# Half of the last down-projection chunk in quarters of 256 tokens: a Trainium2 kernel and one change to it

## The chip, the cores and the metric

The kernel runs on the 8 cores of one Trainium2 chip. Each core has its own engines: PE (TensorE, matrix products), DVE (VectorE), ACT (ScalarE), POOL (GpSimd), and SP (SyncE), which here only issues transfers. Each engine works through its own instruction list in order and waits on semaphores for the others. The cores don't talk to each other: each does 1024 of the 8192 tokens. The metric is the device time of the slowest core. Before the change it is 1507.72 us, the median of 3 runs (1507.36 to 1509.26).

## The reference

One block of a streaming encoder, for x of 4 x 2048 tokens x 2048 channels:

```
h = RMSNorm(x);  P = h @ W_in              # B_a, C_a, v_a, v_b, g_a, g_b
y_a = (B_a * conv3(C_a * v_a)) @ W_a_out
y_b = scale * group_linear(trailing_mean(v_b) - v_b)
x = x + (sigmoid(g_a) * y_a + sigmoid(g_b) * y_b) @ W_o
x = x + (silu(h2 @ W_gate) * (h2 @ W_up)) @ W_down      # h2 = RMSNorm(x)
out = RMSNorm(x)                           # x * rsqrt(mean(x*x) + 1e-6) * final_g
```

The feed-forward width is 5632, 44 blocks of 128. What matters here is the very end: the last part of the product with W_down, its addition to x, and the final RMSNorm, which needs the sum of squares over all 2048 channels of a token before the first value of that token can be written.

## The kernel before

Channels lie on the 128 partitions, tokens along the free dimension. x is held as 16 channel blocks (b) of 128 x 1024 tokens, in two halves (h) of 512 tokens: `x1v[:, h, b, :]`, float32. The 44 feed-forward blocks are done in chunks of 4, 8, 8, 8, 8, 8. Most products run as a seven-product (Strassen-like) scheme over both halves (line 416), but the last chunk's down projection ("dl") runs plainly, one half after the other, so that the final norm of half 0 can run beside the matmuls of half 1.

The order of the work is the order of the Python code in `program()`: it is run once per engine, and each engine emits only its own instructions, in that order. `em.op` adds the waits: a reader waits for the last writers of a resource, a writer for its readers too. Nothing reorders an engine's list.

The tail, line by line:

- `dl_mm(h, b, B, 0, 8)` (line 1251): 8 matmuls of 128x128 by 128x512 bf16 into one bank of PSUM. The list `rot` gives the bank; over most of the tail six banks go round, so PE may be six groups ahead of DVE.
- `dl_post(h, b, B)`: DVE adds the bank to x (`addx`, line 397); ACT squares the result into one of two buffers `tE` (line 407); POOL adds the square to the running sum `SF[:, h]` (line 397), but for the last block, whose square stays in `tE`.
- `fin_rstd(h, i)`: PE multiplies the sum, and then the last square, by a matrix of ones (line 566; a float32 matmul shows as two passes in the trace), which sums over partitions and spreads the sum over them. Then ACT does Ln and Exp in place in bank 6 + h (the factor rsqrt), and copies it to `SF[:, h]` in SBUF (line 400).
- `final(h, b, eng)`: either DVE alone multiplies x by final_g and the factor out of PSUM (line 403), or ACT multiplies by final_g (line 407) and POOL by the factor out of SBUF (line 397). Behind it SP issues the store of that block, 256 KB with 2 KB to a row (line 410).

Half 0's 16 blocks come first. Then, for each block of half 1: matmuls, at b = 1 `fin_rstd(0)`, then `dl_post`, and one `final` of half 0. After the last block come `fin_rstd(1)` and all 16 `final` of half 1, five of which go by ACT and POOL. In half 1 POOL has 14 adds and the multiplications of half 0 given to it.

Of the kernel before, what the change touches and what calls it, by code (L numbers as in the profile page):

```python
# [237 lines left out]
def build_nc():  # L238
# [10 lines left out]
    out_v = out_d.rearrange("p (h b t) -> p h b t", h=2, b=NB)  # L249

    with ExitStack() as es:  # L251
# [4 lines left out]
        prm = sb("prm", [128, 128], F32)  # L256
# [16 lines left out]
        em = Emitter(nc)  # L273
# [9 lines left out]
        s_o = [dsem() for _ in range(2 * NB)]  # L283
# [26 lines left out]
        x1v = fa(0, 2 * XT).rearrange("p (h b t) -> p h b t", h=2, b=NB)  # L310
# [20 lines left out]
        tE = [fa(TB + 6 * p + 4, 512) for p in range(2)]  # L331
# [7 lines left out]
        SF = fa(120, 1024).rearrange("p (h t) -> p h t", h=2)  # L339
        hTh = halo[:, :].rearrange("p (k t) -> p k t", t=16)  # L340
        PW = lambda c: prm[:, c:c + 1]
        G1, G2, GF = 80, 96, 112

        def bank(b):
            return ps[:, b * 512:(b + 1) * 512]

        res = em.resource
        R = {nm: res(nm) for nm in ["prm", "ones", "pos", "cnt", "inv", "tmp16", "hc16", "halo", "xh", "sqh", "rh",
                                    "P1", "P2", "bu", "warm"]}
        r_pl = [res("pl%d" % i) for i in range(2)]  # L350
        r_bank = [res("bank%d" % i, True) for i in range(8)]
# [17 lines left out]
        r_tE = [res("tE%d" % i) for i in range(2)]  # L369
# [4 lines left out]
        r_x1 = [[res("x1_%d_%d" % (h, b)) for b in range(NB)] for h in range(2)]  # L374
# [11 lines left out]
        def actv(slot, op):  # L386
            return ba(120 + 7 * slot + AO[op], 512)

        def program():
# [6 lines left out]
            def tt(out, a, b, op, reads, writes, eng="dve"):  # L396
                em.op(eng, lambda e: e.tensor_tensor(out=out, in0=a, in1=b, op=op), reads, writes)  # L397
# [4 lines left out]
            def stt(out, a, s, b, op0, op1, reads, writes, eng="dve"):  # L402
                em.op(eng, lambda e: e.scalar_tensor_tensor(out=out, in0=a, scalar=s, in1=b, op0=op0, op1=op1), reads,  # L403
                      writes)

            def func(out, a, f, reads, writes, **kw):
                em.op("act", lambda e: e.activation(out=out, in_=a, func=f, **kw), reads, writes)  # L407

            def spdma(out, a, reads, writes, sem):
                em.op("sp", lambda e: e.dma_start(out=out, in_=a), reads, writes, sem=sem, inc=16)  # L410
# [51 lines left out]
            sqc = {"n": 0}  # L462
# [102 lines left out]
            def ones_mm(out, rhs, start, stop, reads, writes):  # L565
                em.op("pe", lambda e: e.matmul(out, ones[:, :], rhs, start=start, stop=stop, skip_group_check=True),  # L566
                      [R["ones"]] + reads, writes)
# [382 lines left out]
            pend = None  # L950
            for n in range(16, 32):
# [24 lines left out]
                pend = mix_parts(j, par)  # L976
# [262 lines left out]
            def dlw(b):  # L1239
                u = b // 4  # L1240
                kb, rr = (RAW[rsl(ND + u)], list(rawq(ND + u).values())) if u < 3 else (PCS[0], [r_dl])
                return ba(kb, 4096).rearrange("p (b f d) -> p b f d", b=4, f=8)[:, b % 4], rr

            def dl_mm(h, b, B, f0, f1):
                w, rr = dlw(b)

                def f(e):
                    ins = None
                    for k in range(f0, f1):
                        op = ("1" if k % 2 == 0 else "2") + str(h + 1)  # L1250
                        ins = e.matmul(bank(B), w[:, k, :], actv(slots[k // 2], op), start=(k == 0), stop=(k == 7),  # L1251
                                       skip_group_check=True)
                    return ins
                rd = [r_act[slots[k // 2]][("1" if k % 2 == 0 else "2") + str(h + 1)] for k in range(f0, f1)]
                em.op("pe", f, rr + rd, [r_bank[B]])

            def dl_post(h, b, B):
                addx(h, b, bank(B), [r_bank[B]])()
                if b == 0:
                    func(SF[:, h, :], x1v[:, h, b, :], AF.Square, [r_x1[h][b]], [r_SF[h]])  # L1260
                    return
                i = sqc["n"] % 2
                sqc["n"] += 1
                func(tE[i], x1v[:, h, b, :], AF.Square, [r_x1[h][b]], [r_tE[i]])
                if b < NB - 1:
                    tt(SF[:, h, :], SF[:, h, :], tE[i], ALU.add, [r_SF[h], r_tE[i]], [r_SF[h]], "pool")
                return i

            def fin_rstd(h, i):
                ones_mm(bank(6 + h), SF[:, h, :], True, False, [r_SF[h]], [r_bank[6 + h]])  # L1270
                ones_mm(bank(6 + h), tE[i], False, True, [r_tE[i]], [r_bank[6 + h]])
                rstd(bank(6 + h), bank(6 + h), [r_bank[6 + h]], [r_bank[6 + h]])
                acopy(SF[:, h, :], bank(6 + h), [r_bank[6 + h]], [r_SF[h]])

            def final(h, b, eng):
                v, rr = x1v[:, h, b, :], [r_x1[h][b]]
                if eng == "pool":
                    func(v, v, AF.Copy, rr + [R["prm"]], rr, scale=PW(GF + b))
                    tt(v, v, SF[:, h, :], ALU.mult, rr + [r_SF[h]], rr, "pool")
                else:  # L1280
                    stt(v, v, PW(GF + b), bank(6 + h), ALU.mult, ALU.mult, rr + [r_bank[6 + h], R["prm"]], rr)
                o = h * NB + b
                spdma(out_v[:, h, b, :], v, rr, [r_out[o]], s_o[o])

            own = [3 * par, 3 * par + 1, 3 * par + 2]
            oth = [3 - 3 * par + q for q in range(3)]
            rot = oth + [6, 7] + [(own + oth)[q % 6] for q in range(2 * NB - 5)]
# [1 line left out]
                dl_mm(0, b, rot[b], 0, 6)  # L1289
            for go in carry:  # L1290
                go()
            pend = None
            lasti = None
            for b in range(NB):
                B = rot[b]
                dl_mm(0, b, B, 6 if b < 5 else 0, 8)
                lasti = dl_post(0, b, B)
            for b in range(NB):
                B = rot[NB + b]
                dl_mm(1, b, B, 0, 8)  # L1300
                if b == 1:
                    fin_rstd(0, lasti)
                i1 = dl_post(1, b, B)
                if b >= 2:
                    final(0, b - 2, "pool" if b % 4 == 1 else "dve")
            final(0, NB - 2, "dve")
            fin_rstd(1, i1)
            final(0, NB - 1, "pool")
            for b in range(NB):
                final(1, b, "pool" if b % 3 == 2 else "dve")  # L1310
            em.wait_tokens("sp", [t for r_ in r_out for t in r_.w])

        @block.sync
# [66 lines left out]
```

How the kernel before makes its waits and increments, by code:

```python
    def wait_tokens(self, engname, toks):  # L183
        if self.cur != engname:
            return
        need = {}
        for (s, v) in toks:
            if need.get(s, 0) < v:
                need[s] = v
        for s, v in need.items():
            if self.waited.get(s, 0) >= v:
                continue
            self.eng.wait_ge(s.h, v)
            self.waited[s] = v
# [13 lines left out]
    def op(self, engname, fn, reads=(), writes=(), sem=None, inc=1):  # L208
        toks = []
        own = self.engsem.get(engname)
        for r in reads:
            toks += r.w
            if r.psum:
                toks += [t for t in r.r if t[0] is not own]
        for w in writes:
            toks += w.w + w.r + w.pr
        if engname == "pe":
            toks = [t for t in toks if t[0] is not own]
        self.wait_tokens(engname, toks)
        ins = fn(self.eng) if self.cur == engname else None
        s = sem if sem is not None else self.engsem[engname]
        s.count += inc
        if ins is not None:
            ins.then_inc(s.h, inc)
        tok = (s, s.count)
        for r in reads:
            r.r.append(tok)
        for w in writes:
            if w.r:
                w.pr = w.r
                w.r = []
                w.w = [tok]
            else:
                w.w.append(tok)
        return tok
```

## Time and profile before

| | us |
|---|---|
| median of 3 runs | 1507.72 |
| the profiled execution's own time | 1508.08 |
| its span on the slowest core (core 4) | 1506.5 |
| spans of the 8 cores | 1499.8 to 1506.5 |
| PE busy | 1445.9 (96%) |
| DVE busy | 1071.3 (71%) |
| last matmul of the down projection, until the end of the span | 25.6 |

All times below are microseconds from the start of core 4's span. The own time of the execution is 1.58 us more than the span. The page's shares are means over the whole run; the change lies in the last 55 us, so that stretch must be read by itself: there the matmuls of the down projection end at 1480.9, and everything behind that is sums, the factor, the final multiplications and the stores.

### The profile page before, as it was taken

To read this page: it belongs to the slowest core of one execution; us is meant where nothing else is said; L and a number is where in the kernel's file an instruction comes from. 1 tells how busy PE (TensorE), PEld (TensorE's weight loads), DVE (VectorE), ACT (ScalarE), POOL (GpSimd) and SP (SyncE) were. 2 spreads that over 40 slices of the span, in tenths; PEclk is the share of its full clock that TensorE was granted. 3 is DMA by queue.
4 is the path that set the end of the run, shared out by engine and by line. 5 is a ranking of instruction groups with operands and counts; after the bars stand their busy time and mean duration, and the time that the engine had idled before them with its cause. 6 is when DMAs were issued, how large, how long until landed. Compare 5 with 4: busy or idle time off the path is not lost.

```text
span 1506.5 us, 19996 instructions; the slowest of 8 cores (1499.8 to 1506.5 us)
## 1 busy us (share of the span) xinstructions
PE 1445.9 (96%) x6885; PEld 650.0 (43%) x6885; DVE 1071.3 (71%) x1665; ACT 290.6 (19%) x475; POOL 276.4 (18%) x288
## 2 busy tenths in 40 slices
PE   8999999899999999999999999999999999999993
PEld 3444444344444444444444344434443444444441
DVE  2767887766676778766777887788778876886454
ACT  3611011121122123330011111111111111111143
POOL 0210000000000026730000320032003200320065
PEclk9999999999999999999999999999999999999997
DMA  9745435366556577554455455545554555455525
GB/s 235 146 72 85 84 56 78 53 86 94 79 82 90 86 194 170 84 82 76 75 90 91 76 81 90 90 75 81 91 91 74 81 90 92 77 81 90 89 58 202
DMA packets 26162, 143.04 MB, mean 95 GB/s; under 512 B 3024, under 2 KB 3280, under 8 KB 11472
## 3 DMA queue, kind: packets, MB, share of 16 engines
q0 software_dynamic: 17568, 116.40, 49.9%
q1 hardware_dynamic: 8496, 25.37, 5.1%
q8 instruction: 56, 0.92, 0.2%
q14 instruction: 42, 0.34, 0.1%
HBM read 249.77 MB, written 8.39 MB: 171 GB/s over the span
## 4 chain that ended last, share of the span: by engine, by line
PE 89%; issue 3%; DVE 3%; POOL 2%; DMA 1%; ACT 1%; POOLq 0%; DVEq 0%; SPq 0%; ACTq 0%
PE ps L416 74%; PE ps L619 9%; DVE arena L397 3%; PE ps L1251 2%; PE ps L1166 2%; PE ps L566 2%; POOL arena L397 2%; DMA arena<-x_t 1%; PE ps L590 1%; ACT arena L407 0%; DVE arena L403 0%; ACT ps L407 0%; PE ps L549 0%; ACT L407 0%; POOLq L251 0%
## 5 line engine op out<-in xcount | busy, mean ns | idle before, releaser
L416 PE MATMUL ps<-arena 128*128 128x512 bf16 x5360 | 1173.3, 381 | 30.1 <-DVE arena L397 28.7
L416 PEld LDWEIGHTS ps<-arena 128*128 128x128 bf16 x5360 | 522.1, 98 | 677.6 <-issue 65.1
L397 DVE TENSOR_TENSOR arena<-ps,arena 128x512 f32<-128x512 f32 (+2 forms) x660 | 451.6, 699 | 274.5 <-PE ps L416 196.6
L397 DVE TENSOR_TENSOR arena<-arena 128x1024 bf16<-128x1024 bf16 (+6 forms) x713 | 480.1, 708 | 18.6 <-ACT arena L407 6.0
L397 POOL TENSOR_TENSOR arena<-arena 128x512 f32<-128x512 f32 (+1 forms) x162 | 210.9, 1315 | 224.6 <-DVE arena L397 164.1
L437 POOL DMA_DIRECT2D arena<-wpack x105 | 56.9, 542 | 821.6 <-PE ps L416 547.3
L400 ACT COPY arena<-ps 128x512 f32<-128x512 f32 (+1 forms) x134 | 74.0, 560 | 438.1 <-PE ps L416 348.5
L619 PE MATMUL ps<-arena 128*128 128x512 bf16 x640 | 140.2, 379 | 2.7 <-POOL arena L397 2.2
L407 ACT ACTIVATE arena<-arena 128x512 f32<-128x512 f32 (+1 forms) x139 | 86.0, 625 | 246.1 <-DVE arena L397 203.2
L397 DVE TENSOR_TENSOR arena<-arena,ps 128x512 f32<-128x512 f32 x106 | 72.6, 684 | 69.4 <-PE ps L416 69.3
L619 PEld LDWEIGHTS ps<-arena 128*128 128x128 bf16 x640 | 62.1, 98 | 79.5 <-issue 6.7
L407 ACT ACTIVATE arena<-arena,prm 128x512 f32<-128x512 f32 (+2 forms) x95 | 70.5, 754 | 99.6 <-DVE arena L397 87.8
L403 DVE SCALAR_TENSOR_TENSOR arena<-arena,prm,ps 128x512 bf16<-128x512 f32 (+1 forms) x71 | 48.4, 741 | 34.4 <-ACT ps L407 27.4
L407 ACT ACTIVATE arena<-ps 128x512 f32<-128x512 f32 x50 | 29.7, 596 | 207.1 <-PE ps L416 185.6
L1251 PE MATMUL ps<-arena 128*128 128x512 bf16 x256 | 55.6, 379 | 0.0
L407 ACT ACTIVATE arena<-ps,prm 128x512 f32<-128x512 f32 x32 | 22.0, 687 | 162.5 <-PE ps L416 101.4
L446 POOL DMA_DIRECT2D arena<-wpack x16 | 8.5, 529 | 173.9 <-PE ps L416 173.9
L1251 PEld LDWEIGHTS ps<-arena 128*128 128x128 bf16 x256 | 25.0, 98 | 30.5 <-issue 0.6
L566 PE MATMUL ps<-arena,ones 128*128 128x512 f32 (+1 forms) x58 | 28.8, 626 | 6.4 <-POOL arena L397 3.4
L1166 PE MATMUL ps<-arena 128*128 128x512 bf16 x128 | 27.8, 379 | 0.0
L403 DVE SCALAR_TENSOR_TENSOR arena<-arena,prm 128x1024 f32<-128x1024 f32 (+1 forms) x20 | 21.2, 1069 | 9.2 <-ACT arena L407 8.3
L403 DVE SCALAR_TENSOR_TENSOR arena<-ps,prm,arena 128x512 f32<-128x512 f32 x32 | 23.8, 743 | 0.0
(28 smaller groups left out, 110.7 us busy)
## 6 DMA issues: line engine op xcount, KB each, us to landing
arena<-wpack POOLq DMA_DIRECT2D x106, 1024.0 KB, 9.6
arena<-x_t SPq DMA_DIRECT2D x8, 1024.0 KB, 15.2
arena<-x_t SPq DMA_DIRECT2D x16, 512.0 KB, 14.2
out<-arena SPq DMA_DIRECT2D x32, 256.0 KB, 3.2
arena<-wpack POOLq DMA_DIRECT2D x16, 320.0 KB, 4.9
arena<-x_t SPq DMA_DIRECT2D x1, 128.0 KB, 2.6
prm<-sparams SPq DMA_DIRECT2D x1, 64.0 KB, 2.7
pos_sb<-pos SPq DMA_DIRECT2D x1, 8.0 KB, 11.9
```

Source lines behind the costliest of these rows:

```text
L397: em.op(eng, lambda e: e.tensor_tensor(out=out, in0=a, in1=b, op=op), reads, writes)
L400: em.op("act", lambda e: e.copy(out=out, in_=a), reads, writes)
L403: em.op(eng, lambda e: e.scalar_tensor_tensor(out=out, in0=a, scalar=s, in1=b, op0=op0, op1=op1), reads, writes)
L407: em.op("act", lambda e: e.activation(out=out, in_=a, func=f, **kw), reads, writes)
L416: ins = e.matmul(out, lhs(k), rhs(k), start=(start and k == 0), stop=(k == n - 1), skip_group_check=True)
L437: em.op("pool", lambda e: e.dma_start(out=ba(RAW[rsl(n)], sz), in_=wpack[:, off:off + sz]), writes=list(rawq(n).values()), sem=s_slot[rsl( ...
L446: em.op("pool", lambda e: e.dma_start(out=exb[j % 2], in_=wpack[:, off:off + sz]), writes=[r_ex[j % 2]], sem=s_ex[j % 2], inc=16)
L566: em.op("pe", lambda e: e.matmul(out, ones[:, :], rhs, start=start, stop=stop, skip_group_check=True), [R["ones"]] + reads, writes)
L590: ins = e.matmul(bank(B)[:, o + 16 * n_:o + 16 * n_ + 16], w[:, k % 8, :], hTh[:, k, :], start=(k == 0), stop=(k == 15))
L619: ins = e.matmul(bank(B), q[w + ("1" if k < 8 else "2")][:, k % 8, :], mv(k), start=(k == 0), stop=(k == 15), skip_group_check=True)
L1166: ins = e.matmul(bank(B + h), w[:, e_, k % 2, g, k // 2, :], actv(slots[k // 2], "%d%d" % (k % 2 + 1, h + 1)), start=(k == 0), stop=(k == ...
L1251: ins = e.matmul(bank(B), w[:, k, :], actv(slots[k // 2], op), start=(k == 0), stop=(k == 7), skip_group_check=True)
```

## The change

Half 0 is as before. Half 1's 512 tokens are now done in two quarters (q) of 256 tokens:

- `q_mm(q, p, B)`: for the channel blocks 2p and 2p + 1, 8 matmuls each of 128x128 by 128x256, side by side in one bank. So there are 16 groups of 16 short matmuls in place of 16 groups of 8 long ones, and every weight block is loaded twice.
- `q_post`: DVE adds the bank to two blocks of x at once; ACT squares them into a 512-wide buffer. The square of p = 0 goes straight into the sum `SQ[q]`. For p = 1 to 6 the sum is made by POOL in quarter 0 and by DVE in quarter 1. The square of p = 7 stays in `tE`.
- `q_rstd`: four float32 matmuls with ones, 256 wide, into half q of bank 7; Ln and Exp there; and Exp once more into SBUF for POOL (in place of the copy).
- `q_final`: as `final`, but 256 wide, and one store for two blocks, 256 KB with 1 KB to a row.

Half 0's finals now come two per group, one by DVE and one by ACT and POOL. `q_rstd(0)` stands at the second group of quarter 1, and quarter 0's blocks 0 to 11 are finished beside quarter 1's groups. Its blocks 12 to 15 and all of quarter 1 come after `q_rstd(1)`.

```diff
+            def q_mm(q, p, B):
+                def f(e):
+                    for i in range(2):
+                        w, _ = dlw(2 * p + i)
+                        for k in range(8):
...
+                            ins = e.matmul(bank(B)[:, 256 * i:256 * i + 256], w[:, k, :],
+                                           actv(slots[k // 2], op)[:, 256 * q:256 * q + 256], start=(k == 0),
...
+            def q_post(q, p, B, eng):
+                b = 2 * p
+                v, rr = pair(b, q), [r_xq[q][b], r_xq[q][b + 1]]
+                tt(v, two(bank(B)), v, ALU.add, [r_bank[B]] + rr, rr)
+                if p == 0:
+                    func(two(SQ[q]), v, AF.Square, rr, [r_SQ[q]])
+                    return
+                i = sqc["n"] % 2
+                sqc["n"] += 1
+                func(two(tE[i]), v, AF.Square, rr, [r_tE[i]])
+                if p < 7:
+                    tt(SQ[q], SQ[q], tE[i], ALU.add, [r_SQ[q], r_tE[i]], [r_SQ[q]], eng)
+                return i
+
+            def q_rstd(q, i):
+                o = bank(7)[:, 256 * q:256 * q + 256]
+                for n_, (src, rs) in enumerate(((SQ[q], r_SQ[q]), (tE[i], r_tE[i]))):
+                    for hf_ in range(2):
+                        ones_mm(o, src[:, 256 * hf_:256 * hf_ + 256], n_ + hf_ == 0, n_ + hf_ == 2, [rs], [r_bank[7]])
+                func(o, o, AF.Ln, [r_bank[7]], [r_bank[7]], scale=1.0 / D, bias=EPS)
+                func(rq_[q], o, AF.Exp, [r_bank[7]], [r_SQ[q]], scale=-0.5)
+                func(o, o, AF.Exp, [r_bank[7]], [r_bank[7]], scale=-0.5)
+
+            def q_final(q, b, eng):
...
+                if b % 2:
+                    o = NB + 8 * q + b // 2
+                    v2, r2 = pair(b - 1, q), [r_xq[q][b - 1], r_xq[q][b]]
+                    spdma(out_v[:, 1, b - 1:b + 1, 256 * q:256 * q + 256], v2, r2, [r_out[o]], s_o[o])
...
+            for q in range(2):
+                for p in range(8):
+                    B = rot[nb]
+                    nb += 1
+                    q_mm(q, p, B)
+                    if q == 0 and p == 1:
+                        fin_rstd(0, lasti)
+                    if q == 1 and p == 1:
+                        q_rstd(0, iq[0])
+                    iq[q] = q_post(q, p, B, "dve" if q else "pool")
+                    if q == 0 and p >= 2 or q == 1 and p < 2:
+                        m = 8 * q + p - 2
+                        final(0, 2 * m, "dve")
+                        final(0, 2 * m + 1, "pool")
+                    if q == 1 and p >= 2:
+                        q_final(0, 2 * p - 4, "pool")
+                        q_final(0, 2 * p - 3, "dve")
+            q_rstd(1, iq[1])
+            for b in range(12, NB):
+                q_final(0, b, "pool" if b % 2 else "dve")
             for b in range(NB):
-                B = rot[NB + b]
-                dl_mm(1, b, B, 0, 8)
-                if b == 1:
-                    fin_rstd(0, lasti)
-                i1 = dl_post(1, b, B)
-                if b >= 2:
-                    final(0, b - 2, "pool" if b % 4 == 1 else "dve")
-            final(0, NB - 2, "dve")
-            fin_rstd(1, i1)
-            final(0, NB - 1, "pool")
-            for b in range(NB):
-                final(1, b, "pool" if b % 3 == 2 else "dve")
+                q_final(1, b, "pool" if b % 3 == 2 else "dve")
```

Three places in the engines' lists. The waits name semaphores: sm1 counts ACT's instructions, sm2 DVE's, sm3 PE's, sm4 POOL's.

DVE, the last blocks of half 1 and the start of the last finals, before (the 512-wide adds out of `ps` are `addx`, the L403 rows are finals):

```order
L403 SCALAR_TENSOR_TENSOR arena<-arena,prm,ps 128x512 [waits sm2]
L397 TENSOR_TENSOR arena<-ps,arena 128x512 [waits sm3] x2
L403 SCALAR_TENSOR_TENSOR arena<-arena,prm,ps 128x512 [waits sm2]
L397 TENSOR_TENSOR arena<-ps,arena 128x512 [waits sm3]
L403 SCALAR_TENSOR_TENSOR arena<-arena,prm,ps 128x512 [waits sm2] x2
L403 SCALAR_TENSOR_TENSOR arena<-arena,prm,ps 128x512 [waits sm2,sm1]
L403 SCALAR_TENSOR_TENSOR arena<-arena,prm,ps 128x512 [waits sm2] x10
```

And after the change, the last groups of quarter 1 and the start of the last finals:

```order
L397 TENSOR_TENSOR arena<-ps,arena 128x2x256 [waits sm3]
L397 TENSOR_TENSOR arena<-arena 128x512 [waits sm2,sm1]
L403 SCALAR_TENSOR_TENSOR arena<-arena,prm,ps 128x256
L397 TENSOR_TENSOR arena<-ps,arena 128x2x256 [waits sm3]
L397 TENSOR_TENSOR arena<-arena 128x512 [waits sm2,sm1]
L403 SCALAR_TENSOR_TENSOR arena<-arena,prm,ps 128x256
L397 TENSOR_TENSOR arena<-ps,arena 128x2x256 [waits sm3]
L403 SCALAR_TENSOR_TENSOR arena<-arena,prm,ps 128x256
L403 SCALAR_TENSOR_TENSOR arena<-arena,prm,ps 128x256 [waits sm1]
L403 SCALAR_TENSOR_TENSOR arena<-arena,prm,ps 128x256 x9
```

The sum's additions (arena<-arena) have moved onto DVE, each right behind the addition to x and with a wait for ACT between them.

PE, around `q_rstd(0)` and at the end, after the change (before, the ones matmuls of half 0 stand behind the second group of half 1, and those of half 1 at the end, with nothing between):

```order
L1297 MATMUL ps<-arena 128x256 [waits sm2]
L1297 MATMUL ps<-arena 128x256 x15
L566 MATMUL ps<-arena,ones 128x256 [waits sm4]
L566 MATMUL ps<-arena,ones 128x256
L566 MATMUL ps<-arena,ones 128x256 [waits sm1]
L566 MATMUL ps<-arena,ones 128x256
L1297 MATMUL ps<-arena 128x256 [waits sm2]
L1297 MATMUL ps<-arena 128x256 x15
```

A set of ones matmuls that waits for POOL now stands in the middle of PE's list, with six groups of down-projection matmuls behind it.

The stores on SP and POOL's work, as the difference between the two lists:

```order
-L397 TENSOR_TENSOR arena<-arena 128x512 x37
+L397 TENSOR_TENSOR arena<-arena 128x512 x28
+L397 TENSOR_TENSOR arena<-arena 128x256 x13
```

```order
-L410 DMA out<-arena 128x512 x32
+L410 DMA out<-arena 128x512 x16
+L410 DMA out<-arena 128x2x256 x16
```

POOL loses nine 512-wide instructions and gains thirteen 256-wide ones. The number of stores is the same; half of them now have rows of half the length.

## Rows read from the trace of the kernel before

**Rows 1.** The page: its head.

```profile
span 1506.5 us, 19996 instructions; the slowest of 8 cores (1499.8 to 1506.5 us)
```

**Rows 2.** Timeline of PE, 1448 to 1490: start, us, instruction, [idle before, releaser].

```profile
1454.87 1.88 PE L566 MATMUL ps<-arena,ones 128*128 128x512 f32 x4
1456.58 24.34 PE L1251 MATMUL ps<-arena 128*128 128x512 bf16 x112
1484.32 2.54 PE L566 MATMUL ps<-arena,ones 128*128 128x512 f32 x4 [3.40 <-POOL arena L397]
```

**Rows 3.** Chain that ended last, 1480 to 1508: start, us, what.

```profile
1484.32 2.56 PE ps L566 x4
...
1486.96 0.59 ACT ps L407
...
1487.63 0.59 ACT ps L407
...
1488.35 0.58 ACT arena L400
```

**Rows 4.** Timeline of POOL, 1450 to 1508.

```profile
1460.78 1.27 POOL L397 TENSOR_TENSOR arena<-arena 128x512 f32<-128x512 f32 x1 [7.17 <-ACT arena L407]
1462.25 1.28 POOL L397 TENSOR_TENSOR arena<-arena 128x512 f32<-128x512 f32 x1 [0.20 <-POOL arena L397]
...
1489.70 7.41 POOL L397 TENSOR_TENSOR arena<-arena 128x512 f32<-128x512 f32 x6 [5.53 <-ACT arena L407]
```

**Rows 5.** Timeline of DVE, 1450 to 1508.

```profile
1453.41 0.69 DVE L397 TENSOR_TENSOR arena<-ps,arena 128x512 f32<-128x512 f32 x1 [1.03 <-PE ps L1251]
1455.14 0.69 DVE L397 TENSOR_TENSOR arena<-ps,arena 128x512 f32<-128x512 f32 x1 [1.03 <-PE ps L1251]
...
1489.04 7.33 DVE L403 SCALAR_TENSOR_TENSOR arena<-arena,prm,ps 128x512 f32<-128x512 f32 x11 [6.01 <-ACT arena L400]
```

**Rows 6.** Timeline of all engines near 80: an addition within SBUF on DVE.

```profile
80.07 0.69 DVE L397 TENSOR_TENSOR arena<-arena 128x512 f32<-128x512 f32 x1
80.68 0.74 DVE L403 SCALAR_TENSOR_TENSOR arena<-arena,prm,ps 128x512 bf16<-128x512 f32 x1
```

**Rows 7.** Timeline of ACT, 1450 to 1508.

```profile
1454.20 0.63 ACT L407 ACTIVATE arena<-arena 128x512 f32<-128x512 f32 x1 [0.98 <-DVE arena L397]
...
1460.00 1.15 ACT L407 ACTIVATE arena<-arena 128x512 f32<-128x512 f32 x2
...
1488.84 3.78 ACT L407 ACTIVATE arena<-arena,prm 128x512 f32<-128x512 f32 x6
```

**Rows 8.** Groups by line and form: the 256-wide instructions; busy us, mean ns.

```profile
L397 DVE TENSOR_TENSOR arena<-arena,prm 128x256 f32<-128x256 f32 x1 | 0.4, 425 | 0.0
L407 ACT ACTIVATE arena<-arena 128x256 f32<-128x256 f32 x1 | 0.4, 417 | 0.0
```

**Rows 9.** Timeline of SP, 1490 to 1508: the last stores.

```profile
1491.06 10.93 SPq L410 DMA_DIRECT2D out<-arena  x17
```

**Rows 10.** Stretches: us, busy (x) of PE PEld DVE ACT POOL, granted clock, DMA share, GB/s.

```profile
1492.00:1503.00 11.00, 0.00 (x0) 0.00 (x0) 4.37 (x7) 0.61 (x2) 5.11 (x5) 0.50 1.04 348
```

**Rows 11.** The page, DMA issues: count, KB each, median us to landing.

```profile
out<-arena SPq DMA_DIRECT2D x32, 256.0 KB, 3.2
...
arena<-x_t SPq DMA_DIRECT2D x1, 128.0 KB, 2.6
```

**Rows 12.** Timeline of PE, 43 to 46: short matmuls, each with its own weights.

```profile
43.85 0.96 PE L590 MATMUL ps<-halo,arena 128*128 128x16 bf16 x32
```

**Rows 13.** Timeline of PE, 525 to 550: a pause of PE.

```profile
539.81 10.48 PE L416 MATMUL ps<-arena 128*128 128x512 bf16 x40 [1.97 <-DVE arena L397]
```

**Rows 14.** Stretches around pauses of PE, columns as in Rows 10.

```profile
536.00:540.00 4.00, 2.03 (x10) 0.76 (x9) 3.11 (x7) 0.00 (x0) 0.00 (x0) 1.00 0.98 164
540.10:543.40 3.30, 3.30 (x10) 1.07 (x9) 2.11 (x5) 0.14 (x1) 0.00 (x0) 0.50 0.98 181
...
1485.60:1506.50 20.90, 1.26 (x2) 0.00 (x0) 7.33 (x11) 5.43 (x9) 7.41 (x6) 0.50 0.70 233
```

More of the change, by code:

```diff
@@ L1283, in final @@
                 spdma(out_v[:, h, b, :], v, rr, [r_out[o]], s_o[o])
+            r_SQ = [res("SQ%d" % q) for q in range(2)]
+            SQ = [SF[:, 1, :], fa(124, 512)]
+            rq_ = [SF[:, 1, 0:256], fa(124, 256)]
+            em.hand(r_SQ, list(r_act[0].values()))
+            def q_mm(q, p, B):
+                def f(e):
+                    ins = None
+                    for i in range(2):
+                        w, _ = dlw(2 * p + i)
+                        for k in range(8):
+                            op = ("1" if k % 2 == 0 else "2") + "2"
+                            ins = e.matmul(bank(B)[:, 256 * i:256 * i + 256], w[:, k, :],
+                                           actv(slots[k // 2], op)[:, 256 * q:256 * q + 256], start=(k == 0),
+                                           stop=(k == 7), skip_group_check=True)
+                    return ins
+                rd = [r_act[slots[k]][o] for k in range(4) for o in ("12", "22")]
+                em.op("pe", f, dlw(2 * p)[1] + rd, [r_bank[B]])
@@ new lines, in pair, with two @@
+            def pair(b, q):
+                return x1v[:, 1, b:b + 2, 256 * q:256 * q + 256]
+            def two(ap):
+                return ap.rearrange("p (b t) -> p b t", b=2)
+            def q_post(q, p, B, eng):
[11 more added lines that the diff above has]
+                return i
@@ new lines, in q_final @@
+            def q_final(q, b, eng):
+                v, rr = x1v[:, 1, b, 256 * q:256 * q + 256], [r_xq[q][b]]
+                if eng == "pool":
+                    func(v, v, AF.Copy, rr + [R["prm"]], rr, scale=PW(GF + b))
+                    tt(v, v, rq_[q], ALU.mult, rr + [r_SQ[q]], rr, "pool")
+                else:
+                    stt(v, v, PW(GF + b), bank(7)[:, 256 * q:256 * q + 256], ALU.mult, ALU.mult,
+                        rr + [r_bank[7], R["prm"]], rr)
+                if b % 2:
+                    o = NB + 8 * q + b // 2
+                    v2, r2 = pair(b - 1, q), [r_xq[q][b - 1], r_xq[q][b]]
+                    spdma(out_v[:, 1, b - 1:b + 1, 256 * q:256 * q + 256], v2, r2, [r_out[o]], s_o[o])
@@ L1291, in program @@
                 go()
-            pend = None
             lasti = None
@@ L1297, in program @@
                 lasti = dl_post(0, b, B)
-            for b in range(NB):
-                B = rot[NB + b]
-                dl_mm(1, b, B, 0, 8)
-                if b == 1:
-                    fin_rstd(0, lasti)
-                i1 = dl_post(1, b, B)
-                if b >= 2:
-                    final(0, b - 2, "pool" if b % 4 == 1 else "dve")
-            final(0, NB - 2, "dve")
-            fin_rstd(1, i1)
-            final(0, NB - 1, "pool")
-            for b in range(NB):
-                final(1, b, "pool" if b % 3 == 2 else "dve")
+            r_xq = [[res("xq%d_%d" % (q, b)) for b in range(NB)] for q in range(2)]
+            for q in range(2):
+                for b in range(NB):
+                    em.hand(r_xq[q][b], [r_x1[1][b]])
+                    r_xq[q][b].w = list(r_x1[1][b].w)
+            nb = NB
+            iq = [None, None]
+            for q in range(2):
+                for p in range(8):
[17 more added lines that the diff above has]
+                q_final(0, b, "pool" if b % 2 else "dve")
+            for b in range(NB):
+                q_final(1, b, "pool" if b % 3 == 2 else "dve")
             em.wait_tokens("sp", [t for r_ in r_out for t in r_.w])
```

## The prediction

> **What bounds the kernel now.** The page's head comes first: the slowest core's span is 1506.5 [rows 1], while the whole execution took 1508.08. The timeline of PE comes next. The down projection's matmuls follow each other without a pause at (24.34 - 0.38) / 111 = 0.216 us each until 1480.92, with the half-0 ones matmuls between them for 1456.58 - 1454.87 = 1.71 us; then PE stands idle for 3.40 us waiting for POOL, and only then sums half 1 [rows 2]. So up to 1480.92 PE is the bound, and the last 25.6 us are a serial tail. The chain of waits and the lists of POOL, DVE and SP split it: POOL's backlog of adds to 1484.32 (3.4), ones matmuls 2.56, Ln, Exp and the copy to 1488.93 (2.0) [rows 3]; DVE starts its finals at 1489.04 [rows 5]; SP's first store of the last lot waits for POOL's first multiplication, 1489.70 + 1.27, and starts at 1491.06 [rows 4, 9]. From there 17 stores of 262 kB, 4.46 MB, go out. The reader should see that neither DVE (done at 1496.4) nor POOL (1497.1) ends the span, but the transfers: in 1492 to 1503 they run at 348 GB/s with the DMA engines fully busy [rows 10]. 4.46 MB at 348 GB/s is 12.8 us; from the first issue to the end of the span are 15.44 us; so 2.6 us are start and end.
>
> **The change part by part, on the clock of that execution.** Half 0 ends as before, its last group at 1454.87 - 16 x 0.216 = 1451.42.
>
> Matmuls. 256 of 256 columns replace 128 of 512. The trace has no 256-wide one. Half of 0.216 is 0.108; from below that is the floor. From above: a 16-column matmul with a weight load of its own comes every 0.96 / 32 = 0.030 us at most [rows 12], so if none of a weight load were hidden the pitch would be 0.137, 7.4 us more in all. At 512 columns the load is hidden wholly, and 0.030 is well under 0.108, so I take 0.109: a group of 16 takes 1.75, against 1.73 for a long group of 8.
>
> The Trainium skill ("TensorE: Matmul & The Clock Gate", section "Back-to-back issue gap") speaks against halving the columns: in a stream of weight load and matmul the spacing is set by both, and 128 columns cost 81 ns there, not 56. By that rule, as an estimate, 256 columns would cost some 0.132, and it is a rival below. The short matmuls of this trace do not show such a surplus beyond 0.030 for the pair.
>
> POOL in quarter 0. Its first add (p = 1) still waits for the factor of half 0 on ACT and starts at 1460.78, the next at 1462.25 [rows 4]. Before add 6 come four multiplications of half 0 in between (p = 2 to 5), so add 6 is the eighth instruction behind the one at 1462.25. At a pitch of (7.41 - 1.27) / 5 = 1.23 [rows 4] it ends at 1462.25 + 8 x 1.23 + 1.27 = 1473.4. PE reaches the ones matmuls of quarter 0 at 1451.42 + 2 x 1.75 + 1.71 + 8 x 1.75 = 1470.6, finds the sum unfinished and stands 2.9 us, to 1473.5. That is a new wait in the middle of PE's list, and the six groups of quarter 1 are queued behind it. The ones matmuls themselves (the same columns as before in smaller pieces) take 1.88 [rows 2] to 1475.4. PE then ends its last group at 1473.5 + 1.71 + 6 x 1.75 = 1485.7, 4.8 later than before.
>
> DVE in quarter 1 is the larger new wait. ACT has `q_rstd(0)` ahead of the square of p = 1. A 256-wide ACT instruction on PSUM is the 512-wide one (0.59, [rows 3]) less the difference of the forms on SBUF, 0.63 - 0.417 [rows 7, 8]: 0.38. With 0.08 between dependent ones, Ln starts at 1475.46, the last Exp at 1476.38, the square behind it, pipelined, at 1476.7. It ends at 1477.3; DVE has been held in its add since 1471.6, does it at 1477.4, the next final 0.61 later [rows 6] and p = 2's addition to x at 1478.0 + 0.66 = 1478.7. From then on each group costs DVE: addition to x 0.69, handover to ACT 0.10 (1454.10 to 1454.20, [rows 5, 7]), square 0.63, handover back 0.10 (1488.93 to 1489.04, [rows 3, 5]), add to the sum 0.61 until the next starts [rows 6], quarter final 0.39 ((7.33 - 0.74) / 10 = 0.66 for 512 columns [rows 5], less 256 columns' 0.69 - 0.425 [rows 5, 8]). That is 2.52 per group against 1.75 on PE. DVE stands idle through the square because its own next instruction needs it. PE is not held, since six banks are ahead, but DVE takes p = 7 at 1478.7 + 5 x 2.52 = 1491.3. Before, DVE took its last block 0.1 us after PE had ended. Five groups times 0.77 is 3.9 us lost here, beside the late start.
>
> The factor of quarter 1. The ones matmuls write bank 7, which the final of block 11 reads; it ends at 1491.3 + 0.61 + 0.47 = 1492.35, the square of p = 7 a little earlier. PE starts at 1492.5 (0.14 after the release, as POOL's end at 1484.18 to 1484.32). It has then been idle for 6.8 us, and the granted clock will be down: in before it fell at the end of the tail, to 0.50, 1.2 GHz [rows 14]. At half clock 1.88 becomes 3.76: 1496.25. Ln, Exp, Exp start every 0.46 behind 1496.33, so the last at 1497.25; ACT's copy of block 13, 0.50, ends at 1498.0; POOL needs 0.11 and 0.64 (half of 1.27; up to 1.27 if its cost were all fixed): 1498.8. SP issues at 1498.9. Before: 1491.06. So the chain to the first late store is 7.8 us longer.
>
> The stores give that back in part. Behind this point are 10 stores (four blocks of quarter 0 make two, quarter 1 eight) in place of 17. DVE's 13 finals at 0.39 and POOL's 7 at 0.62 outrun them. 2.62 MB at 348 GB/s are 7.5 us, plus the same 2.6 for start and end: 10.2, 5.3 less than before. Rows of 1 KB in place of 2 KB: nothing if bytes are the limit, double (7.5 us more) if each packet costs the same whatever its size. The one load with 1 KB rows, 128 KB, lands in 2.6 us, a store of 256 KB in 3.2 [rows 11]; near the lower end I take 0.3. The Trainium skill ("DMA: Bandwidth & Descriptors", section "Where 436 GB/s comes from") gives the HBM side, about 358 GB/s a core, as the limit of such transfers. The 348 here agree, and by that rule the 0.3 would be zero.
>
> **The sum.** The span ends at 1498.9 + 10.2 + 0.3 = 1509.4, 2.9 later than 1506.5: +7.8 chain, -5.3 transfers, +0.3 rows, with rounding. The execution's own time lies 1.58 above its span, 1511.0; the median of the runs is 0.36 below that execution's 1508.08, so the forecast is 1510.6. A change of 0.2%, 3.0 us here, is about what can be told from none: below 1504.7 is faster, over 1510.7 slower.
>
> **Rivals.**
> 1. The handshake is hidden and PE stays the bound. Then DVE takes p = 7 at 1486.0, the square ends at 1487.4, the ones matmuls (PE idle for 1.5 us, clock still full) at 1489.1, POOL's first product at 1491.7, first issue 1491.8; end 1502.2, time 1503.4: faster. It needs a cycle of at most 1.75 on DVE. The waits say no: the addition to the sum names ACT's semaphore right behind the addition to x. From 1.9 us per group up the gain has sunk below 3 us. Chance 0.08.
> 2. PE doesn't stand at `q_rstd(0)`: POOL is less late than its list says. That takes 2.9 off: 1507.7. For it: POOL's instructions are simple and its spans even; against it: its adds last 1.27 to 1.28 each time [rows 4]. Chance 0.10.
> 3. The pause at 1470.6 drops the clock. After a pause of 1.97 us at 537.8 [rows 13] the granted clock was 0.50 in 540.1 to 543.4 [rows 14]. The new pause is longer. If the ones matmuls fall wholly into such a stretch they take 1.7 to 1.9 more, and everything behind starts later: 1512.3. Chance 0.20.
> 4. The pair of weight load and matmul costs 0.132 to 0.137. PE reaches the ones matmuls of quarter 0 at 1474.4, 0.9 after POOL is done, and the rest shifts by 0.9: 1511.5; the 6 us are mostly swallowed by waits. Chance 0.04.
> 5. Packets, not bytes, limit the stores half way to the bound: +3.7, 1514.3. Chance 0.08.
>
> The forecast itself has 0.50, with its own range of 1509.4 to 1511.9; it straddles the line, 0.27 within and 0.23 over. Same is 0.27 + 0.10 and 0.03 from the others, 0.40; slower 0.23 + 0.29, 0.52; faster 0.08. The range of 1507.0 to 1513.5 leaves out rival 1 and most of rival 5.
>
> **What would show it.** PE idle some 3 us ahead of the first 256-wide ones matmuls, released by POOL; DVE idle some 0.8 us per group of quarter 1 ahead of its adds, released by ACT, and additions to x every 2.5 us; ones matmuls of quarter 1 at granted clock 0.50, ending about 1496; first of the last 10 stores near 1499; GB/s near 348 in the stores. I am wrong if the additions to x come every 1.8 us, if PE does not pause, or if the last stores run under 300 GB/s.

## The result, and the profile after

The changed kernel takes 1514.79 us (median of 6 runs, 1514.0 to 1515.14), the kernel before 1508.93 in the same comparison (6 runs, 1507.36 to 1509.46). The ratio is 1.0041, 95% interval 1.0029 to 1.0052: slower by 5.9 us. The forecast was 1510.6 or 2.9 us slower, with a range to 1513.5; the sign was right, the size half of what came, and the time lies above the range. Here and in the experiments, some executions of several kernels show one die at a lower granted clock and take 30 to 270 us longer; the ratios leave these out, the medians don't.

Core 4 is the slowest again, with a span of 1513.3 us. Its last half-0 matmuls end 0.80 us later than in the profile of before (1452.22 and 1451.42), with the same code up to there, so all predicted moments are to be read with 0.80 added. This is PE's timeline through the tail (start, length, instruction, idle time ahead of it and its releaser), which answers to [rows 2]:

```profile
1455.71 1.88 PE L566 MATMUL ps<-arena,ones 128*128 128x512 f32 x4
1457.43 14.14 PE L1297 MATMUL ps<-arena 128*128 128x256 bf16 x128
1474.38 1.97 PE L566 MATMUL ps<-arena,ones 128*128 128x256 f32 x8 [2.82 <-POOL arena L397]
1476.18 10.64 PE L1297 MATMUL ps<-arena 128*128 128x256 bf16 x96
1493.79 3.38 PE L566 MATMUL ps<-arena,ones 128*128 128x256 f32 x8 [6.97 <-DVE arena L403]
```

128 short matmuls take 14.14 us and 96 take 10.64, so one takes 3.50 / 32 = 0.109. PE pauses 2.82 us for POOL at quarter 0's sum, and 6.97 us for DVE at quarter 1's, whose ones matmuls then take 3.38 instead of 1.97. DVE's timeline in quarter 1 shows why the second pause is so long; [rows 5, 6] are the same instructions before:

```profile
1482.22 0.68 DVE L397 TENSOR_TENSOR arena<-ps,arena 128x512 f32<-128x512 f32 x1
1483.78 0.69 DVE L397 TENSOR_TENSOR arena<-arena 128x512 f32<-128x512 f32 x1 [0.88 <-ACT arena L407]
1484.39 0.47 DVE L403 SCALAR_TENSOR_TENSOR arena<-arena,prm,ps 128x256 f32<-128x256 f32 x1
1484.78 0.68 DVE L397 TENSOR_TENSOR arena<-ps,arena 128x512 f32<-128x512 f32 x1
```

From one addition to x to the next are 2.56 us, of which DVE stands idle for 0.88, released by ACT. All of this is close to the forecast. The end is not. The stretches behind the first late store (issued at 1500.00), with the columns of [rows 10]:

```profile
1501.00:1508.00 7.00, 0.00 (x0) 0.00 (x0) 2.92 (x8) 0.43 (x2) 3.02 (x5) 0.50 1.03 341
1508.00:1509.50 1.50, 0.00 (x0) 0.00 (x0) 0.00 (x0) 0.00 (x0) 0.00 (x0) 0.50 0.38 135
1509.50:1513.30 3.80, 0.00 (x0) 0.00 (x0) 0.00 (x0) 0.00 (x0) 0.00 (x0) 0.50 0.00 0
```

The stores run at 341 GB/s and have all landed by 1509.5, 0.7 us before the forecast's end (1509.4 + 0.80). Then for 3.8 us no engine works and no byte moves. The view of the instructions at the end of the program (line 251: xcount, duration in ns, start) names the one that is still open:

```profile
L251 DVEq DRAIN  x1: 4674/4674/4674, 1499.3 to 1499.3; - x1
L251 POOLq DRAIN  x1: 11541/11541/11541, 1501.5 to 1501.5; - x1
L251 SPq DRAIN  x1: 7/7/7, 1509.5 to 1509.5; - x1
L251 SPq EVENT_SEMAPHORE  x1: 17/17/17, 1513.3 to 1513.3; - x1
```

Each engine ends its program with a DRAIN, and all wait for each other behind it. SP's is at 1509.5, after the last store. POOL's began at 1501.5, while its last multiplications were still running, and lasted to 1513.1. POOL's timeline shows when its last instruction ended, 1499.19 + 4.83 = 1504.02:

```profile
1499.19 4.83 POOL L397 TENSOR_TENSOR arena<-arena 128x256 f32<-128x256 f32 x7 [3.99 <-ACT arena L407]
```

So POOL's DRAIN stays open for 9.07 us behind POOL's last instruction. The same view of the kernel before:

```profile
L251 DVEq DRAIN  x1: 6301/6301/6301, 1490.1 to 1490.1; - x1
L251 POOLq DRAIN  x1: 13449/13449/13449, 1492.7 to 1492.7; - x1
L251 SPq DRAIN  x1: 7/7/7, 1506.3 to 1506.3; - x1
```

There POOL's last instruction ended at 1489.70 + 7.41 = 1497.11 [rows 4], and its DRAIN at 1492.73 + 13.45 = 1506.18: again 9.07 later. SP's was at 1506.33. On this core the two were level to 0.15 us, so its profile read as if the stores alone set the end. The same rows of the other seven cores of before would have told them apart: there POOL's DRAIN ended 0.1 to 1.0 us after SP's, and 0.2 us before the end of the core's span. The chain of waits of both kernels ends in POOL's multiplications, not in a store. This is its last piece before (start, us, what):

```profile
1494.66 2.45 POOL arena L397 x2
```

And its last three after:

```profile
1501.48 0.07 issue
1501.55 1.10 POOLq L251
1502.65 1.37 POOL arena L397 x2
```

### The profile page after: what moved, and what is told of

Its sections match the earlier page's. It is cut to its first block, busy times and chain, and to the rows that moved or that the text cites. A ratio compares the mean times of both kernels' runs of the same rounds, so it can differ in the third digit from the quotient of the medians.

```text
span 1513.3 us, 20176 instructions; the slowest of 8 cores (1507.9 to 1513.3 us)
## 1 busy us (share of the span) xinstructions
PE 1440.8 (95%) x6893; PEld 665.6 (44%) x7025; DVE 1072.1 (71%) x1675; ACT 295.7 (20%) x490; POOL 274.9 (18%) x292
## 4 chain that ended last, share of the span: by engine, by line
PE 88%; issue 4%; DVE 4%; ACT 1%; DMA 1%; POOL 1%; DVEq 0%; POOLq 0%; SPq 0%; ACTq 0%
PE ps L416 73%; PE ps L619 8%; DVE arena L397 3%; PE ps L566 2%; PE ps L1251 2%; PE ps L1166 2%; DMA arena<-x_t 1%; POOL arena L397 1%; ACT arena L407 1%; PE ps L590 1%; DVE arena L403 0%; ACT ps L407 0%; PE ps L1297 0%; PE ps L549 0%; ACT L407 0%
## 5 line engine op out<-in xcount | busy, mean ns | idle before, releaser
L416 PE MATMUL ps<-arena 128*128 128x512 bf16 x5250 | 1166.5, 381 | 36.4 <-DVE arena L397 29.1
L397 POOL TENSOR_TENSOR arena<-arena 128x512 f32<-128x512 f32 (+2 forms) x166 | 209.4, 1275 | 232.6 <-DVE arena L397 159.9
L619 PE MATMUL ps<-arena 128*128 128x512 bf16 x624 | 139.1, 379 | 3.5 <-POOL arena L397 2.2
L407 ACT ACTIVATE arena<-arena,prm 128x512 f32<-128x512 f32 (+3 forms) x107 | 76.1, 722 | 99.6 <-DVE arena L397 87.8
L407 ACT ACTIVATE arena<-ps 128x512 f32<-128x512 f32 (+1 forms) x52 | 30.5, 589 | 207.3 <-PE ps L416 185.6
L403 DVE SCALAR_TENSOR_TENSOR arena<-arena,prm,ps 128x512 bf16<-128x512 f32 (+2 forms) x75 | 46.2, 673 | 33.9 <-ACT ps L407 32.9
L566 PE MATMUL ps<-arena,ones 128*128 128x512 f32 (+2 forms) x70 | 32.1, 596 | 14.3 <-DVE arena L403 7.0
L1297 PE MATMUL ps<-arena 128*128 128x256 bf16 x256 | 28.4, 273 | 0.0
L1251 PE MATMUL ps<-arena 128*128 128x512 bf16 x126 | 27.7, 379 | 0.1
L1166 PE MATMUL ps<-arena 128*128 128x512 bf16 x125 | 27.6, 379 | 0.2
L403 DVE SCALAR_TENSOR_TENSOR arena<-arena,prm 128x1024 f32<-128x1024 f32 (+1 forms) x20 | 21.2, 1069 | 9.2 <-ACT arena L407 8.3
```

The costliest lines, as they stand in the source:

```text
L416: ins = e.matmul(out, lhs(k), rhs(k), start=(start and k == 0), stop=(k == n - 1), skip_group_check=True)
L619: ins = e.matmul(bank(B), q[w + ("1" if k < 8 else "2")][:, k % 8, :], mv(k), start=(k == 0), stop=(k == 15), skip_group_check=True)
L1166: ins = e.matmul(bank(B + h), w[:, e_, k % 2, g, k // 2, :], actv(slots[k // 2], "%d%d" % (k % 2 + 1, h + 1)), start=(k == 0), stop=(k == ...
L1297: ins = e.matmul(bank(B)[:, 256 * i:256 * i + 256], w[:, k, :], actv(slots[k // 2], op)[:, 256 * q:256 * q + 256], start=(k == 0), stop=(k ...
```

## The experiments

Nine kernels, each timed in five rounds against the kernel before. Ratios are to the kernel before on the same chip; the chips differ a little, so medians are compared by way of them.

**Is it the DRAIN?** Every final behind the last ones matmuls goes to DVE:

```diff
             for b in range(12, NB):
-                q_final(0, b, "pool" if b % 2 else "dve")
+                q_final(0, b, "dve")
             for b in range(NB):
-                q_final(1, b, "pool" if b % 3 == 2 else "dve")
+                q_final(1, b, "dve")
```

> The changed kernel, with every final behind the last ones matmuls on DVE; POOL has none there. Theory 1 (the end of the program waits for POOL's closing DRAIN, which in both profiles ends 9.07 us after POOL's last instruction: 1497.11 to 1506.18 before, 1504.02 to 1513.09 after): POOL's last instruction is now at 1495.2, its DRAIN ends at 1504.3, and the stores end the span at about 1509.5, 3.8 us less than the changed kernel's 1513.3: median about 1511.0. Theory 2 (the 1 KB rows of the stores, or their completion, cost the extra 3 us): no change against the changed kernel, 1514.8, or a little more because DVE alone makes the data.

Measured: 1511.05 us, ratio 1.0019 (1.0010 to 1.0029), 3.3 us under the changed kernel by the ratios and 3.7 by the medians. The end of the program there, and POOL's last instruction:

```profile
L251 POOLq DRAIN  x1: 9819/9819/9819, 1493.1 to 1493.1; - x1
L251 SPq DRAIN  x1: 7/7/7, 1508.4 to 1508.4; - x1
L251 SPq EVENT_SEMAPHORE  x1: 17/17/17, 1508.5 to 1508.5; - x1
```

```profile
1493.17 0.72 POOL L397 TENSOR_TENSOR arena<-arena 128x256 f32<-128x256 f32 x1 [1.73 <-ACT arena L407]
```

POOL is through at 1493.89, its DRAIN at 1502.9, and the span ends with SP's last wait. Theory 1 holds and theory 2 falls: the stores still have 1 KB rows, and 3 to 4 us are gone. The ratio of 1.0019 is also the one that was forecast for the change itself, 1510.6 to 1507.72; that fits a forecast which lacked only the DRAIN, but it does not check its other terms one by one.

**The same edit on the kernel before**, `final(1, b, "dve")` for all 16:

> The kernel before, with all 16 finals of half 1 on DVE (five were on POOL). Theory 1: POOL's DRAIN would end at 1490.97 + 9.07 = 1500.0, but in before the stores end at 1506.33, 0.15 us behind the DRAIN, so at most 0.3 us is gained: same as before, 1508.9. If instead the DRAIN alone set the end of before and stores were early, it gains 2 us or more. Theory 2: same as before as well.

Measured: 1508.01, ratio 0.9998 (0.9988 to 1.0007), no change. In before the stores' end lies just behind the DRAIN's on the slowest core and at most 1.0 us ahead of it on the others, so taking POOL away there gains nothing that the ratio can show.

**And the other way round on the kernel before**, with more POOL at the end:

```diff
             for b in range(NB):
-                final(1, b, "pool" if b % 3 == 2 else "dve")
+                final(1, b, "pool" if b % 2 else "dve")
```

> The kernel before, with every second final of half 1 on POOL (eight, the last block's among them, in place of five). Theory 1 (POOL's closing DRAIN lasts to 9.07 us behind its last instruction and ends the span): POOL's last instruction moves from 1497.1 to 1500.8, the DRAIN's end from 1506.2 to 1509.9, and the span with it: 3.5 us more than before, median 1512.1. Rival (stores end the span, DVE and POOL are both ahead of them): 0 to 0.5 us more, 1509.

Measured: 1511.6, ratio 1.0022 (1.0013 to 1.0031), 3.3 us slower by the ratio. POOL's timeline and its DRAIN:

```profile
1490.45 11.07 POOL L397 TENSOR_TENSOR arena<-arena 128x512 f32<-128x512 f32 x9 [5.59 <-ACT arena L407]
```

```profile
L251 POOLq DRAIN  x1: 15267/15267/15267, 1495.3 to 1495.3; - x1
L251 SPq DRAIN  x1: 7/7/7, 1505.5 to 1505.5; - x1
```

Last instruction at 1501.52, DRAIN to 1510.6, span 1510.8, while SP's own DRAIN stands at 1505.5. Three POOL multiplications more, on an engine that still finishes 4 us ahead of SP, cost 3.3 us. That is the mechanism by itself, without any of the change.

**DVE's handshake.** The addition of square p to the sum goes behind the next group's addition to x:

```diff
                 i = sqc["n"] % 2
                 sqc["n"] += 1
+                if q == 1 and p > 1:
+                    j = 1 - i
+                    tt(SQ[q], SQ[q], tE[j], ALU.add, [r_SQ[q], r_tE[j]], [r_SQ[q]], eng)
                 func(two(tE[i]), v, AF.Square, rr, [r_tE[i]])
-                if p < 7:
+                if p < 7 and q == 0:
                     tt(SQ[q], SQ[q], tE[i], ALU.add, [r_SQ[q], r_tE[i]], [r_SQ[q]], eng)
```

> The changed kernel, with each add to the sum of quarter 1 moved behind the next group's addition to x on DVE, so that DVE does not stand idle through ACT's square. Theory (handshake): additions to x come every 1.75 us with PE, p = 7 at about 1486.9 in place of 1492.5, ones matmuls of quarter 1 start near 1488.7 in place of 1493.8, and the span ends 5.2 to 6.6 us earlier (the more if the clock is still up): median 1508.2 to 1509.6, at or just under the kernel before. Rival (the wait for ACT only moves, or DVE's own 1.6 us per group does not keep up): 0 to 2 us gained, 1513 or more.

Measured: 1509.69, ratio 1.0007 (0.9998 to 1.0016), 5.1 us under the changed kernel by the ratios, just short of the expected 5.2 to 6.6. DVE no longer waits:

```profile
1481.47 0.69 DVE L397 TENSOR_TENSOR arena<-ps,arena 128x512 f32<-128x512 f32 x1
1482.08 0.93 DVE L397 TENSOR_TENSOR arena<-arena 128x512 f32<-128x512 f32 x1
1482.93 0.47 DVE L403 SCALAR_TENSOR_TENSOR arena<-arena,prm,ps 128x256 f32<-128x256 f32 x1
1483.32 0.68 DVE L397 TENSOR_TENSOR arena<-ps,arena 128x512 f32<-128x512 f32 x1
```

A group takes 1.75 to 1.85 us. Two losses are still there. The first is the clock, on PE's timeline and in the stretches of this kernel:

```profile
1472.71 3.41 PE L566 MATMUL ps<-arena,ones 128*128 128x256 f32 x8 [2.80 <-POOL arena L397]
1475.96 10.64 PE L1297 MATMUL ps<-arena 128*128 128x256 bf16 x96
```

```profile
1472.70:1475.90 3.20, 3.19 (x8) 2.58 (x9) 0.00 (x0) 0.00 (x0) 3.20 (x3) 0.54 0.67 252
```

Behind PE's pause of 2.80 us the granted clock was 0.54 over the ones matmuls, nearly all of it at 1.2 GHz, and they took 3.41 in place of the 1.97 on the slowest core of the changed kernel. The second is POOL's DRAIN: SP's stands at 1504.5, the span ends at 1508.6. That is about as much as in the changed kernel (3.8), so it hardly shrank the gain; it keeps the end of the span 4 us behind the stores'.

```profile
L251 POOLq DRAIN  x1: 11537/11537/11537, 1496.8 to 1496.8; - x1
L251 SPq DRAIN  x1: 7/7/7, 1504.5 to 1504.5; - x1
L251 SPq EVENT_SEMAPHORE  x1: 17/17/17, 1508.5 to 1508.5; - x1
```

**PE's wait at quarter 0's sum.** The ACT and POOL finals of half 0 are spread later:

```diff
                         final(0, 2 * m, "dve")
-                        final(0, 2 * m + 1, "pool")
+                    late = {2: 1, 4: 3, 6: 5, 7: 7, 8: 9, 9: 11, 10: 13, 11: 15}
+                    if 8 * q + p in late:
+                        final(0, late[8 * q + p], "pool")
```

> The changed kernel, with ACT and POOL's finals of half 0 spread later (blocks 1 and 3 only ahead of POOL's add 6, not 1, 3, 5, 7), so that quarter 0's sum is ready 2.46 us sooner. Theory (PE's wait of 2.82 us at the first quarter's ones matmuls is on the path): that wait falls to about 0.4 us and everything behind starts 2.4 us sooner: median about 1512.4. Rival (DVE's handshake in quarter 1 swallows it, being the slower chain anyway): under 0.5 us gained, 1514.5.

Measured: 1513.44 (7 runs), ratio 1.0029 (1.0018 to 1.0040), 1.8 us under the changed kernel by the ratios. PE's wait fell from 2.82 to 0.83 us, not to 0.4. The interval overlaps that of the change, so the time alone does not settle it. The trace settles that the wait shrank, on all eight cores; what that is worth shows in the versions below.

**Two and three edits together.** The handshake and the tail first, then all three:

> The changed kernel with two of the three edits, the skewed adds and no POOL behind the last ones matmuls; PE still waits 2.8 us for quarter 0's sum, and on some cores the clock falls there. Theory: the skew alone was held by POOL's DRAIN (its stores ended 4.0 us before the span), so both together give 3.5 to 4 us over the skew alone (1509.7): 1505.7 to 1506.2. Rival (gains do not add): 1508 or more. Against the three edits together it prices PE's wait with the other two losses gone: 1.5 to 3 us.

> The changed kernel with all three edits: no POOL instruction behind the last ones matmuls, quarter 1's adds moved one group later, and POOL's finals of half 0 spread later. Theory (three separate losses, of which the POOL DRAIN hides the others' gain when left in): from the last 512-wide matmul of half 0, the first ones matmuls of quarter 1 start 35.2 us later (41.8 in the changed kernel, 38.6 with the skew alone), the stores end the span 49.5 to 51.3 us after it (61.3 in the changed kernel, 55.3 in before): median 1502.8 to 1504.6, 4 to 6 us under the kernel before. Rival (256-wide groups cost PE, DVE and the stores so much that halves are as good): no better than before, 1508 or more.

Measured: 1505.87, ratio 0.9982 (0.9972 to 0.9992) with two, 1502.85, ratio 0.9964 (0.9951 to 0.9978) with three. Both are as expected. Against the changed kernel that is 8.9 us with two, where the two alone gave 3.3 and 5.1, and 11.6 with three, where the third alone gave 1.8 more: within the intervals the gains add. By the difference of the two versions the third edit is worth 2.7 us with the other losses gone. Not all of it is the wait: on the slowest cores of the two profiles PE waits 2.0 us less at quarter 0 (2.81, 0.82), and quarter 1's ones matmuls, at full clock, take 1.97 and not 3.19. That second part is luck of the core: with three edits these matmuls took 3.4 to 3.6 on five of the eight cores.

**Are quarters needed?** The kernel before, with no POOL finals at all (`final(..., "dve")` for both halves):

> The kernel before, with all finals of both halves on DVE, so that POOL has only its adds. DVE has 0.61 + 0.66 us per block against 1.73 on PE. Theory (the first late store waits for POOL's backlog of 3.4 us at the sum of half 1 and for POOL's final of block 15, and stores go at the same rate once they start): the sum is ready 2 to 3 us sooner, the first late store starts 2.5 to 3.5 us sooner, and the span ends 2 to 3 us sooner: median 1505.6 to 1506.6. Rival (the adds' own chain of 1.47 us per block, or the stores, keep the end where it is): under 0.7 us gained.

Measured: 1503.36, ratio 0.9966 (0.9954 to 0.9979), 5.1 us faster, twice what I expected. PE's timeline:

```profile
1457.32 24.34 PE L1251 MATMUL ps<-arena 128*128 128x512 bf16 x112
1483.12 1.95 PE L566 MATMUL ps<-arena,ones 128*128 128x512 f32 x4 [1.46 <-POOL arena L397]
```

The wait of 3.40 us [rows 2] is 1.46, and behind it the clock was still up, so the ones matmuls took 1.95 and not 2.54. The first late store also did not wait for a POOL final, and 16 stores were left behind the sum in place of 17. Taking POOL's multiplications away brings nearly as much as the three edits to the quarters.

**The version that follows from all this.** Quarters, all sums on POOL and nothing else there, all finals on DVE, and no factor in SBUF:

```diff
-                acopy(SF[:, h, :], bank(6 + h), [r_bank[6 + h]], [r_SF[h]])
...
-                func(rq_[q], o, AF.Exp, [r_bank[7]], [r_SQ[q]], scale=-0.5)
...
-                    iq[q] = q_post(q, p, B, "dve" if q else "pool")
...
+                    iq[q] = q_post(q, p, B, "pool")
+                    for _ in range((0, 0, 1, 1, 2, 2, 2, 2, 2, 2, 1, 1, 0, 0, 0, 0)[8 * q + p]):
+                        final(0, nf[0], "dve")
+                        nf[0] += 1
+                    for _ in range((1, 1, 3, 3, 3, 1)[p - 2] if q and p >= 2 else 0):
+                        q_final(0, nf[1], "dve")
+                        nf[1] += 1
...
-                q_final(0, b, "pool" if b % 2 else "dve")
+                q_final(0, b, "dve")
...
-                q_final(1, b, "pool" if b % 3 == 2 else "dve")
+                q_final(1, b, "dve")
```

> Quarters as in the changed kernel, but POOL makes all the sums and nothing else, DVE all the finals (spread over the groups where DVE has room: one or two of half 0, then one to three of quarter 0), and the factor is not brought to SBUF any more (one ACT instruction less at the end of each sum). Theory: PE waits nowhere at quarter 0's sum, its groups end 31.4 us after the last 512-wide group of half 0 has ended, quarter 1's ones matmuls start about 1.5 us later at full clock, the first of 10 late stores about 5.5 us after PE's last group, and the stores end the span: 8 us under the kernel before, median 1500.7. Rival (10 late stores and 20 late finals on DVE at 0.39 us bind as they do in the version with all three edits, and DVE falls behind in the groups): 1502.5 or more.

Measured: 1501.2 (6 runs), ratio 0.9945 (0.9930 to 0.9960): 8.3 us under the kernel before by the ratio, the lowest ratio here, though its interval overlaps those of the two next (0.9951 to 0.9978 and 0.9954 to 0.9979). On PE nothing waits at quarter 0:

```profile
1470.88 1.89 PE L566 MATMUL ps<-arena,ones 128*128 128x256 f32 x8
1472.61 10.64 PE L1296 MATMUL ps<-arena 128*128 128x256 bf16 x96
1484.88 1.97 PE L566 MATMUL ps<-arena,ones 128*128 128x256 f32 x8 [1.62 <-POOL arena L397]
```

This does not price the quarters by themselves. The halves without POOL finals still copied the factor to SBUF, and their last DVE finals waited for that copy, some 0.7 us (0.59 for the copy and the handover). From the start of half 0's ones matmuls to the end of the span, the quarters took 43.3 to 43.7 us on six cores and the halves 46.2 to 46.9 on eight. On the other two cores, 6 and 7, it was 46: without any pause of PE ahead, the granted clock was 0.81 over quarter 1's matmuls (1468.5 to 1475 on core 6), and 96 of them took 12.75 us in place of 10.64. Neither core was the slowest, as both came early to the tail. What the quarters give beside a version of the halves without that copy was not measured.

## Why the prediction was wrong

By its own steps:

- The matmuls: taken at 0.109 us, measured 0.109. The prediction's estimate from the Trainium skill, "TensorE: Matmul & The Clock Gate", section "Back-to-back issue gap", by which the pair of weight load and matmul would cost some 0.132 at 256 columns (rival 4), does not hold for this stream. The estimate carried the surplus that the section has at 128 columns (81 less 56 ns) over to 256, for which it has no figure of a stream.
- POOL's backlog in quarter 0: a wait of 2.9 us forecast, 2.82 measured. Rival 2 is out.
- DVE's handshake: 2.52 us per group forecast, 2.56 measured; p = 7 at 1491.3, with the 0.80 1492.1, measured 1492.47. Rival 1 is out, and the skewed kernel shows that it was the order of two instructions and no lack of DVE time.
- The factor at half clock: forecast 3.76 us, measured 3.38 on this core and 3.75 on the slowest core of the first experiment. Rival 3, the clock falling at the first pause too, did not strike the slowest core of this profile (1.97 us for quarter 0's ones matmuls), but it struck five of the eight: 3.39 to 3.75 on cores 1, 2, 3, 6 and 7, all behind the same pause of 2.8. From the start of half 0's ones matmuls to the end of the span these five took 59.4 to 59.8 us, the three others 57.6 to 58.0. They didn't set the time of this execution only because they came to the tail 2.7 to 7.2 us earlier than core 4. The prediction gave this a chance of 0.20, as if all cores went one way.
- The first late store: 1498.9, with the 0.80 1499.7, measured 1500.0.
- The stores: 341 GB/s against the 348 taken; 1 KB rows cost under 0.2 us on 10 stores, 0.3 was taken. Rival 5 is out. From the first issue to the last landing 10.5 us were taken and 9.5 measured: their end, 1510.2 with the 0.80, came at 1509.5. The 2.6 for start and end had been read off to the end of the span before, and so held some of what is not transfer.

**The step that failed** is in the reading of before: that neither DVE (done at 1496.4) nor POOL (1497.1) ends the span, but the transfers. POOL's DRAIN, open for 9.07 us behind its last instruction, was level with the transfers on this core and ended the span on the seven others; after the change it ended it on all eight. With that term the sum would have been: POOL's first late product at 1498.8, six more at 0.62 to 1502.5, and 9.07 to 1511.6, which is 5.1 us over the 1506.5 of before instead of 2.9. (The six came 0.69 apart, (4.83 - 0.72) / 6, which adds 0.4.) The forecast for the change without this term, a ratio of 1.0019, is what the kernel with no POOL at its end measured. The views held the evidence: the chain of waits of before ended in POOL's multiplications at 1497.1 and said nothing about the 9.4 us to the end of the span, which I filled with the stores because their rate fitted. The instructions of the program's end, line 251, had the duration in a row.

The difference of 5.9 us is accounted for by the runs: 3.3 to 3.7 for the DRAIN, and the rest the balance between a longer chain (handshake, backlog, half clock) and seven stores fewer at the end. The profiles say the same: counted from the start of half 0's ones matmuls, the stores' end moved by 2.3 us (51.46 to 53.76) and the end of the span by 3.6 more. So the forecast's 2.9 was 0.6 too long for the stores and lacked 3.6 for the DRAIN.

The forecast of the time itself, 1510.6, missed by 4.2 us, and 1.2 of these are no step of the sum: it was set against the 1507.72 of the first three runs, and the kernel before had 1508.93 over all six.

## What to carry to other kernels

An engine's last instruction is not its end: look at every engine's closing instruction, on every core, before calling the last transfer the bound, and keep a slow-closing engine's work out of the tail even when it has idle time there. Two paths that end within 0.2 us of each other look like one; a change that shortens one of them can only be judged after both are found. And when an engine adds up what a neighbour makes of its own results (here DVE, with ACT's squares of x), put the add one step later, or the engine pays the round trip to its neighbour in every step.

## What the runs showed of the hardware

POOL's DRAIN ended 9.07 us behind POOL's last instruction on each of the eight cores in all eleven profiles, to 0.01 us (on the slowest cores 1497.11 to 1506.18, 1504.02 to 1513.09, 1501.52 to 1510.6 in the kernels before, after and with more POOL at the end), behind 256-wide and 512-wide products alike; DVE's ended 0.05 us behind its last. What POOL does in that time, and whether the weight loads that it issues have to do with it, stays open: the loads were left on POOL in every kernel, and it was not tried without them.

An add on DVE with both inputs in SBUF takes 0.69 us, and 0.82 to 1.31 in the versions with skewed adds, where it started while a product of POOL was running (those that started in the last 0.1 us of one kept their 0.68). This is the row of the kernel with all three edits that took longest:

```profile
1480.55 0.69 DVE L397 TENSOR_TENSOR arena<-ps,arena 128x512 f32<-128x512 f32 x1
1481.15 1.31 DVE L397 TENSOR_TENSOR arena<-arena 128x512 f32<-128x512 f32 x1
1482.39 0.47 DVE L403 SCALAR_TENSOR_TENSOR arena<-arena,prm,ps 128x256 f32<-128x256 f32 x1
```

The instructions with one input from PSUM, ahead and behind, keep their 0.69 and 0.47. In the changed kernel the add starts first and keeps its 0.69, and POOL's product beside it takes 0.84, where it takes 0.72 alone. The Trainium skill, "SBUF — State Buffer", section "SBUF: two separate sides", states that a DVE instruction with two SBUF inputs and a GpSimd one that reads SBUF exclude each other for their whole length; the rows agree. I had left this out of the cost of moving the sum to DVE; here it cost DVE at most 0.6 us in a group.
